# One input slab fewer in block 1: the index keys move into the slab of the last low-rank columns, and a DMA makes their second copy

## The chip, the cores and the metric

The kernel runs on one core of one Trainium2 chip. The metric is the device time of one execution in microseconds. Before the change the median of three executions is 3003.49 us (3001.04 to 3005.55).

## The reference, cut to what matters

Three transformer-like blocks run one after the other on 512 tokens of width 1024, all in fp32. Only the input projection of block 1 and its index scores are touched:

```python
proj = _rms_norm(h, mix_norm[l]) @ w_in[l]
attn_cols, rwkv_cols, gate_cols = _split(proj, (ATTN_IN, RWKV_IN, GATE_IN))
q, k, v, q_idx, k_idx, w_idx = _split(attn_cols, (512, 512, 512, 8 * 64, 64, 8))
...
head_scores = relu(einsum('bqhd,bsd->bqhs', q_idx, k_idx) * 64 ** -0.5)   # one key for all 8 index heads
scores = einsum('bqhs,bqh->bqs', head_scores, w_idx) * 8 ** -0.5
_, sel = top_k(where(causal, scores, -inf), 128)
...
r, k, v, w_lo, a_lo, g_lo = _split(z, (512, 512, 512, 64, 64, 160))       # z: the shifted rwkv_cols
```

The index keys are 64 columns, the index weights 8 columns, and the last of the low-rank columns of the RWKV part (`g_lo` from its 128th on) are 32 columns: 104 columns, which is less than the 128 of one slab.

## The kernel before, in words

Every weight matrix is cut into slabs of 128 x 1024 fp32 (512 KB): 8 blocks of 128 x 128, which give one output tile of 128 columns x 512 tokens. A slab goes through four engines. SyncE's queue loads it into one of four slots (`RING`, L1250), paced by TensorE's count of slabs begun. ScalarE rounds it to its high part (`high_turn`, L1282), GpSimd subtracts to get the low part in four pieces (`low_parts`, L3120), both two slabs ahead (`LOOK`). TensorE then makes 8 x 3 matmuls of 512 columns (`product`, L384 to L386: high x high, high x low, low x high), and ScalarE copies the bank to its tile `W(i)` of the work space.

Block 1's input part has 32 such slabs, p = 0 to 31. `A_TILES` (L341) names the tile that each fills: 0 to 15 (queries, keys, values, index queries), then 30 (index keys, twice: rows 0 to 63 and again rows 64 to 127), then 31 (low-rank columns in rows 0 to 31, index weights in rows 32 to 39, zeros below), then 16 to 29 (the RWKV part). The keys stand twice since a matmul takes both its operands from the same rows: in a tile of index queries the even head lies in rows 0 to 63, the odd head in rows 64 to 127.

From p = 8 on, TensorE, ScalarE and GpSimd run a loop in step (L708, L1541, L3155), with side work between the slabs: sums for the norms of queries and keys (p = 9 to 12), flips of the bias table (p = 13 to 16, L684), transposes of the values (p = 15 and 16, L731), and from p = 18 to 29 (`A_SCORES`) two index scores after each slab (`index_score`, L691). Ahead of the first of them, tile 31 is transposed (L735), and VectorE copies the index weights out of the transposed tile (L2466). VectorE adds the scores up (L2481) and picks the top 128 beside the later slabs (L2495, L2497). Before the last slab the logits of the first attention step are made (L711). After the loop come 32 attention steps, with the block's gate slabs in between (`early_gates`), and the rest of the program, whose slabs follow in one stream. The order on each engine is written out by hand; waits are on semaphores that count.

On ScalarE the turn of p = 16 reads: round a slab, copy the finished bank to its tile (L1544), two flip copies (L1569), two value copies (L1575). The gate stage has the same sequence that the change adds, a copy, a wait for that copy, and a DMA on ScalarE's queue:

```python
act.copy(staging[:, s, :], bank[t % 4][:, :]).then_inc(S("gate_out"), 1)      # L1340
act.wait_ge(S("gate_out"), t + 1)
act.dma_start(gate_place(t), staging[:, s, :]).then_inc(S(f"gate_stored_{s}"), 16)
```

Of the kernel before, what the change touches and what calls it, by code (L numbers as in the profile page):

```python
# [34 lines left out]
P = 128  # L35
# [3 lines left out]
DC = D // P  # L39
HD = 64  # L40
RING = 4
SLAB = DC
LOOK = 2
# [110 lines left out]
def program(nc, a, out):  # L154
    ctx = ExitStack()
    with ctx:
# [40 lines left out]
        def W(i, n=1):  # L197

            if i >= NW:
                g, k = divmod(i - NW, DC)  # L200
                return (x_raw if g else xh_plain)[:, k:k + n, :].rearrange("p c t -> p (c t)")
            return work[:, i * T:(i + n) * T]
# [48 lines left out]

        stream = [("w_in_a", 0, 32, DC), ("w_gates1", 0, 16, DC), ("w_merge1", 0, 8, 0), ("w_out1", 0, DC, DC)]
        stream += feed_forward("w_gu", 2, "w_down1", PARTS1)
# [86 lines left out]

        A_TILES = list(range(16)) + [30, 31] + list(range(16, 30))  # L341
        A_ALONE, A_SUMS, A_FLIPS, A_VALUES, A_SCORES = 8, range(9, 13), range(13, 17), (15, 16), range(18, 30)
        PICKS, PICKS_ALONE = TOPK // 8, 4
# [20 lines left out]
        def _(pe):  # L364
            n = Count()
# [155 lines left out]
            def turn(parts, b, who, row=0):  # L521

                if last[b]:
                    pe.wait_ge(*last[b])
                for in_, at in parts:
                    m, f = in_.shape[0], in_.shape[-1]
                    ins = pe.transpose(bank[b][0:f, at:at + m], in_, ident[row:row + m, row:row + m])  # L527
                ins.then_inc(psum_for[who], hand(b, who))
                return last[b]
# [157 lines left out]
            def index_score(i, h):  # L687

                r = slice(HD * (h % 2), HD * (h % 2) + HD)
                pe.wait_ge(*last[4 + h % 2])  # L690
                pe.matmul(bank[4 + h % 2][:, 0:(i + 1) * P], W(12 + h // 2)[r, i * P:(i + 1) * P],  # L691
                          W(30)[r, 0:(i + 1) * P], start=True, stop=True)\
                    .then_inc(psum_for["act"], hand(4 + h % 2, "act"))
                scored.append(handed["act"])
# [12 lines left out]

            for p in range(A_ALONE, 32):  # L708
                if p == 31:
                    mark("attention")  # L710
                    logits(0)  # L711
# [20 lines left out]
                if p in A_SCORES:  # L732
                    if p == A_SCORES[0]:
                        pe.wait_ge(*last[A_TILES.index(31) % RING])
                        turn([(W(31)[:, t * P:(t + 1) * P], t * P) for t in range(NT)], 4, "dve")  # L735
                    g = 2 * A_SCORES.index(p)
                    for e in range(2):
                        index_score(1 + (g + e) // 8, (g + e) % 8)
# [531 lines left out]
        def _(act):  # L1270
# [269 lines left out]

            for p in range(A_ALONE, 32):  # L1541
                high_turn()
                act.wait_ge(psum_for["act"], n.next(psum_for["act"]))
                act.copy(W(A_TILES[p]), bank[p % RING][:, :]).then_inc(evac, n.up(evac))  # L1544
                if p == A_ALONE:
                    bias_table()
# [1554 lines left out]
        def _(pool):  # L3101
# [52 lines left out]
            pool.dma_start(cst[:, 4 * P:NCST], a["cst"][:, 4 * P:NCST]).then_inc(S("const_ready"), 16)  # L3154
            low_parts(LOOK + 32 - RING)  # L3155
            pool.wait_ge(S("const_ready"), 16)
# [145 lines left out]
def arrays_of(i):  # L3302
# [16 lines left out]
    tiles += [_tile(w, slice(rk + c * P, rk + (c + 1) * P)) for c in range(14)]  # L3319
    tiles += [_odd(w, [(0, 2048, 64), (64, 2048, 64)]), _odd(w, [(0, rk + 14 * P, 32), (32, 2112, 8)])]  # L3320
    A["w_in_a"] = _slabs(tiles[:16] + tiles[30:] + tiles[16:30], 1)
# [90 lines left out]
```

## Time and profile before

| | |
|---|---|
| executions | 3001.04, 3003.49, 3005.55 us |
| the profiled execution | 3006.18 us, its span 3004.4 us |
| busy: TensorE / GpSimd / VectorE / ScalarE | 96% / 50% / 43% / 38% |
| mean granted TensorE clock | 0.978 of full |
| slabs in the program / in block 1's input part | 442 / 32 |

The span runs from the first instruction to the last; the execution's own time is 1.78 us longer. Busy time of TensorE is modelled: matmuls are pipelined, a single one shows 0.39 us while the next begins 0.227 us after it, so the distance between starts is what a matmul costs.

### The profile page before, as it was taken

How to read it: one execution, taken by the hardware profiler on the slowest of the kernel's cores; microseconds unless marked ns; L12 is line 12 of the kernel's file. 1: busy time of each engine (PE TensorE's matmuls, PEld its weight loads, DVE VectorE, ACT ScalarE, POOL GpSimd, SP SyncE). 2: the span in 40 equal slices, each digit the busy share in tenths (PEclk: the TensorE clock that was granted, in tenths of full speed). 3: DMA queues.
4: the chain of work that ended last, by engine and by line, in shares of the span. 5: the costliest groups of instructions: out<-in, count | busy, mean ns of one | idle time of the engine just before them, and what ended most of it. 6: DMA issues, size and time to landing. Idle time of an engine off the chain costs nothing.

```text
span 3004.4 us, 41096 instructions
## 1 busy us (share of the span) xinstructions
PE 2879.0 (96%) x15572; PEld 2296.6 (76%) x15572; DVE 1281.2 (43%) x2029; ACT 1153.7 (38%) x1685; POOL 1511.7 (50%) x1883
## 2 busy tenths in 40 slices
PE   7999989899999999999999999989999988999998
PEld 6776668788888886788888887858777676888886
DVE  4066574554212555632362226051476733562222
ACT  4534532443222427444432224343544424442222
POOL 5445521356555674647575554515326314665653
PEclk9999999999999999999999999989999898999999
DMA  4322100233333432336322322312212104422232
GB/s 139 101 85 89 64 26 3 92 120 98 98 93 97 140 106 83 109 108 207 116 95 98 99 98 86 125 39 91 67 60 91 50 27 145 170 96 94 98 98 84
DMA packets 80675, 284.17 MB, mean 95 GB/s; under 512 B 8969, under 2 KB 9097, under 8 KB 79745
## 3 DMA queue, kind: packets, MB, share of 16 engines
q1 hardware_dynamic: 66240, 236.36, 24.5%
q10 hardware_dynamic: 13296, 41.97, 3.7%
q0 software_dynamic: 976, 3.56, 0.4%
q8 instruction: 117, 1.92, 0.3%
q14 instruction: 46, 0.37, 0.0%
HBM read 260.86 MB, written 20.99 MB: 94 GB/s over the span
## 4 chain that ended last, share of the span: by engine, by line
PE 55%; POOL 19%; issue 17%; DVE 5%; ACT 4%; POOLq 0%; DMA 0%; ACTq 0%; SPq 0%; DVEq 0%
POOL slab_r L3120 19%; PE bank L384 14%; PE bank L386 14%; PE bank L385 14%; PE bank L633 2%; PE bank L610 1%; PE bank L517 1%; PE bank L704 1%; PE bank L1108 1%; PE bank L527 1%; PE bank L752 1%; PE bank L1032 1%; PE bank L943 1%; DVE work L2771 1%; PE bank L1137 0%
## 5 line engine op out<-in xcount | busy, mean ns | idle before, releaser
L3120 POOL TENSOR_TENSOR slab_r<-slab,slab_high 128x256 fp32r<-128x256 f32 x1768 | 1410.9, 830 | 1271.1 <-ACT slab_high L1282 1264.5
L384 PE MATMUL bank<-xh,slab_high 128*128 128x512 f32 x2256 | 906.3, 402 | 14.0 <-POOL slab_r L3120 13.9
L386 PE MATMUL bank<-xh,slab_r 128*128 128x512 f32 x2256 | 882.8, 391 | 0.0
L385 PE MATMUL bank<-x_raw_r,slab_high 128*128 128x512 f32 x2064 | 807.9, 391 | 0.0
L1282 ACT CAST slab_high<-slab 128x1024 fp32r<-128x1024 f32 x442 | 462.8, 1047 | 432.6 <-DMA slab<-in_w_down 209.9
L385 PE MATMUL bank<-work_r,slab_high 128*128 128x512 f32 x1376 | 537.6, 391 | 0.0
L384 PEld LDWEIGHTS bank<-xh,slab_high 128*128 128x128 f32 x2256 | 426.7, 189 | 132.8 <-issue 25.4
L386 PEld LDWEIGHTS bank<-xh,slab_r 128*128 128x128 f32 x2256 | 425.7, 189 | 90.3
L384 PE MATMUL bank<-work_r,slab_high 128*128 128x512 f32 x1184 | 466.4, 394 | 23.1 <-DMA cst<-in_cst 15.5
L386 PE MATMUL bank<-work_r,slab_r 128*128 128x512 f32 x1184 | 462.5, 391 | 0.0
L385 PEld LDWEIGHTS bank<-x_raw_r,slab_high 128*128 128x128 f32 x2064 | 390.5, 189 | 81.0 <-issue 3.9
L385 PEld LDWEIGHTS bank<-work_r,slab_high 128*128 128x128 f32 x1376 | 259.4, 189 | 55.0 <-issue 1.7
L384 PEld LDWEIGHTS bank<-work_r,slab_high 128*128 128x128 f32 x1184 | 223.3, 189 | 73.5 <-DMA cst<-in_cst 15.5
L386 PEld LDWEIGHTS bank<-work_r,slab_r 128*128 128x128 f32 x1184 | 223.4, 189 | 46.6
L2286 DVE TENSOR_TENSOR work<-work,bank 128x512 f32 x64 | 44.0, 688 | 285.4 <-PE bank L386 285.4
L1443 ACT ACTIVATE work<-bank 128x512 f32<-128x512 f32 x56 | 33.6, 600 | 221.3 <-PE bank L386 221.3
L2334 DVE TENSOR_TENSOR work<-work 128x512 f32 (+1 forms) x56 | 41.3, 737 | 164.0 <-ACT work L1443 164.0
L2296 DVE TENSOR_TENSOR work_r<-work,work_r (+1 forms) x86 | 89.4, 1040 | 9.0
L1381 ACT ACTIVATE work<-work 128x512 f32<-128x512 f32 x48 | 30.4, 634 | 158.6 <-DVE work L2278 158.6
L2278 DVE TENSOR_TENSOR work<-work,bank 128x512 f32<-128x512 f32 x48 | 33.0, 688 | 129.6 <-PE bank L386 129.6
L2391 DVE TENSOR_TENSOR work<-work,bank 128x512 f32<-128x512 f32 x56 | 38.4, 687 | 112.1 <-ACT work L1794 93.4
L2354 DVE TENSOR_TENSOR work<-work,bank 128x512 f32 x20 | 13.8, 688 | 159.9 <-PE bank L386 159.9
(465 smaller groups left out, 2774.4 us busy)
## 6 DMA issues: line engine op xcount, KB each, us to landing
slab<-in_w_down SPq DMA_DIRECT2D x88, 512.0 KB, 3.4
slab<-in_w_up SPq DMA_DIRECT2D x64, 512.0 KB, 3.4
slab<-in_w_gates SPq DMA_DIRECT2D x56, 512.0 KB, 3.5
slab<-in_w_merge SPq DMA_DIRECT2D x48, 512.0 KB, 4.1
slab<-in_w_gu SPq DMA_DIRECT2D x44, 512.0 KB, 3.6
slab<-in_w_in_a SPq DMA_DIRECT2D x32, 512.0 KB, 3.6
gates<-staging ACTq DMA_DIRECT2D x56, 256.0 KB, 2.1
slab<-in_w_out SPq DMA_DIRECT2D x24, 512.0 KB, 3.5
```

Source lines behind the costliest of these rows:

```text
L384: first = pe.matmul(bank[b][:, :], wh, mh, start=start, stop=False)
L385: pe.matmul(bank[b][:, :], wh, ml, start=False, stop=False)
L386: end = pe.matmul(bank[b][:, :], wl, mh, start=False, stop=stop)
L633: ins = pe.matmul(bank[b][r, at(q)], W(lhs)[r, part(4 * hf + q)], W(rhs)[r, part(4 * hf + q)], start=True, stop=True)
L1282: act.copy(slab_high[:, slot, :], slab[:, slot, :]).then_inc(S("slab_high"), 1)
L1443: act.activation(W(56 + b), bank[b][:, :], ACT.Relu).then_inc(evac, 1)
L2278: dve.tensor_tensor(X(c), X(c), bank[c % RING][:, :], ALU.add).then_inc(evac, n.up(evac))
L2286: return dve.tensor_tensor(t, t, bank[b][:, :], ALU.add)
L2296: dve.tensor_tensor(low, raw, plain(high), ALU.subtract).then_inc(S("hidden_split"), 1)
L2334: dve.tensor_tensor(dyn(low, i * RING + (first + b)), W(56 + b), W(56 + b), ALU.mult)\
L2391: dve.tensor_tensor(o, W(sg + nb * (j % 2) + g), bank[b][:, :], ALU.mult)\
L3120: low = pool.tensor_tensor(slab_low[:, slot, at], slab[:, slot, at], plain(slab_high[:, slot, at]), ALU.subtract)
```

## The change

The slab of the index keys goes. The 64 key columns are put into the columns 64 to 127 of the slab of tile 31, so that after its matmuls the keys lie in rows 64 to 127 of tile 31, where the odd heads read them. For the even heads ScalarE, after copying the bank to tile 31, waits for that copy and issues a DMA that copies rows 64 to 127 of tile 31 to rows 0 to 63 of tile 30 (128 KB). TensorE waits for that DMA before the first index score. The loop has 31 slabs; the scores stand after slabs 17 to 28, one slab earlier in the loop.

```diff
-        stream = [("w_in_a", 0, 32, DC), ...
+        stream = [("w_in_a", 0, 31, DC), ...
-        A_TILES = list(range(16)) + [30, 31] + list(range(16, 30))
-        A_ALONE, A_SUMS, A_FLIPS, A_VALUES, A_SCORES = 8, range(9, 13), range(13, 17), (15, 16), range(18, 30)
+        A_TILES = list(range(16)) + [31] + list(range(16, 30))
+        A_SLABS = len(A_TILES)
+        A_ALONE, A_SUMS, A_FLIPS, A_VALUES, A_SCORES = 8, range(9, 13), range(13, 17), (15, 16), range(17, 29)
...
 def index_score(i, h):
-                          W(30)[r, 0:(i + 1) * P], start=True, stop=True)\
+                          W(30 + h % 2)[r, 0:(i + 1) * P], start=True, stop=True)\
...
-            for p in range(A_ALONE, 32):
-                if p == 31:
+            for p in range(A_ALONE, A_SLABS):
+                if p == A_SLABS - 1:
                     mark("attention")
                     logits(0)
...
                         turn([(W(31)[:, t * P:(t + 1) * P], t * P) for t in range(NT)], 4, "dve")
+                        pe.wait_ge(S("index_keys"), n.next(S("index_keys"), 16))
...
-            for p in range(A_ALONE, 32):
+            for p in range(A_ALONE, A_SLABS):
                 high_turn()
                 act.wait_ge(psum_for["act"], n.next(psum_for["act"]))
                 act.copy(W(A_TILES[p]), bank[p % RING][:, :]).then_inc(evac, n.up(evac))
+                if A_TILES[p] == 31:
+                    act.wait_ge(evac, n.own(evac))
+                    act.dma_start(W(30)[0:HD, :], W(31)[HD:P, :]).then_inc(S("index_keys"), 16)
...
-            low_parts(LOOK + 32 - RING)
+            low_parts(LOOK + A_SLABS - RING)
...
-    tiles += [_odd(w, [(0, 2048, 64), (64, 2048, 64)]), _odd(w, [(0, rk + 14 * P, 32), (32, 2112, 8)])]
+    tiles += [_odd(w, [(0, rk + 14 * P, 32), (32, 2112, 8), (64, 2048, 64)])]
```

Two places show what moved. The first is TensorE's order from the end of the 17th slab of the loop's count (p = 16, bank 0) to the first index scores (bank 4 and 5). A line of three dots stands for the 22 products between the first and the last of a slab. Before:

```order
L386 MATMUL bank0<-xh,slab_r_51 128x512
L684 MATMUL bank6<-work,cst 128x512 [waits evac_by_act]
...
L384 MATMUL bank1<-xh,slab_high 128x512 [waits evac_by_act,slab_split]
...
L386 MATMUL bank1<-xh,slab_r_51 128x512
L384 MATMUL bank2<-xh,slab_high 128x512 [waits evac_by_act,slab_split]
...
L386 MATMUL bank2<-xh,slab_r_51 128x512
L527 MATMUL bank4<-cst,work 128x128 [waits evac_by_act]
L527 MATMUL bank4<-cst,work 128x128 x3
L691 MATMUL bank4<-work 128x256 [waits evac_by_dve]
L691 MATMUL bank5<-work 128x256 [waits evac_by_act]
```

And now (the line numbers are one higher):

```order
L387 MATMUL bank0<-xh,slab_r_51 128x512
L685 MATMUL bank6<-work,cst 128x512 [waits evac_by_act]
...
L385 MATMUL bank1<-xh,slab_high 128x512 [waits evac_by_act,slab_split]
...
L387 MATMUL bank1<-xh,slab_r_51 128x512
L528 MATMUL bank4<-cst,work 128x128 [waits evac_by_act]
L528 MATMUL bank4<-cst,work 128x128 x3
L692 MATMUL bank4<-work 128x256 [waits evac_by_dve,index_keys]
L692 MATMUL bank5<-work 128x256 [waits evac_by_act]
```

One slab of 24 products stands between the end of p = 16 and the transposes of tile 31, where there were two, and the first score waits for the DMA too.

The second place is ScalarE's turn of p = 16, as it is now (bank 0 is the slab's, banks 6 and 7 the flips', 4 and 5 the values'):

```order
L1284 CAST slab_high<-slab 128x1024 [waits slab_landed_2]
L1546 COPY work<-bank0 128x512 [waits psum_for_act]
L1549 DMA work<-work 64x512 [waits evac_by_act]
L1574 COPY work<-bank6 128x512 [waits psum_for_act]
L1574 COPY work<-bank7 128x512 [waits psum_for_act]
L1580 COPY work<-bank4 128x512 [waits psum_for_act]
L1580 COPY work<-bank5 128x512 [waits psum_for_act]
```

Before, the row of the DMA was not there. The bank of p = 16 was that of the index keys then (tile 30), and is that of tile 31 now.

## Rows read from the trace of the kernel before

**Rows 1.** The page's busy times, and the core's span and clock:

```profile
PE 2879.0 (96%) x15572; PEld 2296.6 (76%) x15572; DVE 1281.2 (43%) x2029; ACT 1153.7 (38%) x1685; POOL 1511.7 (50%) x1883
core 0: 3004.4 us, clock 0.978
```

**Rows 2.** Busy time by stretch, then clock, DMA share, GB/s:

```profile
130.00:140.00 10.00, 10.00 (x49) 8.21 (x48) 0.00 (x0) 4.33 (x7) 4.30 (x7) 1.00 0.30 101
200.00:210.00 10.00, 10.00 (x43) 6.59 (x42) 8.90 (x22) 4.17 (x8) 3.30 (x5) 1.00 0.17 52
350.00:360.00 10.00, 10.00 (x44) 5.93 (x45) 5.32 (x13) 5.91 (x11) 3.44 (x4) 1.00 0.17 65
```

**Rows 3.** TensorE's waits from 60 to 420 us: total, times, longest:

```profile
PE bank L576 <- DVE work L2412: 4.4, 1, 4.4
PE bank L384 <- POOL slab_r L3120: 2.3, 1, 2.3
PE bank L815 <- issue: 1.5, 1, 1.5
PE bank L752 <- ACT work L1603: 0.6, 1, 0.6
PE bank L691 <- DVE small L2466: 0.3, 1, 0.3
```

**Rows 4.** TensorE's timeline around the two slabs: start, duration, instruction:

```profile
128.65 1.88 PE L684 MATMUL bank<-work,cst 128*128 128x512 f32 x4
130.37 1.04 PE L527 MATMUL bank<-cst,work 128*128 128x128 f32 x8
131.16 0.48 PE L384 MATMUL bank<-xh,slab_high 128*128 128x512 f32 x1
...
136.71 0.39 PE L384 MATMUL bank<-xh,slab_high 128*128 128x512 f32 x1
136.94 0.39 PE L385 MATMUL bank<-x_raw_r,slab_high 128*128 128x512 f32 x1
...
142.16 0.60 PE L527 MATMUL bank<-cst,work 128*128 128x128 f32 x4
143.04 0.70 PE L691 MATMUL bank<-work 64*128 64x256 f32 x4 [0.28 <-DVE small L2466]
```

**Rows 5.** ScalarE's timeline of the turns p = 16 and 17:

```profile
128.85 0.58 ACT L1544 COPY work<-bank 128x512 f32<-128x512 f32 x1 [3.85 <-PE bank L386]
129.71 0.58 ACT L1569 COPY work<-bank 128x512 f32<-128x512 f32 x1 [0.28 <-PE bank L684]
132.00 1.07 ACT L1282 CAST slab_high<-slab 128x1024 fp32r<-128x1024 f32 x1
136.91 0.59 ACT L1544 COPY work<-bank 128x512 f32<-128x512 f32 x1 [3.84 <-PE bank L386]
```

**Rows 6.** ScalarE's timeline at the first gate sent out (L1340, L1342):

```profile
245.06 0.59 ACT L1340 COPY staging<-bank 128x512 f32<-128x512 f32 x1
245.68 0.33 ACTq L1342 DMA_DIRECT2D gates<-staging  x1
```

**Rows 7.** Landing of that DMA, and the DMA view: count, KB each, median us:

```profile
DMA to landing us min/median/max: 2.0/2.1/5.0
gates<-staging ACTq DMA_DIRECT2D x56, 256.0 KB, 2.1
work<-x_kept ACTq DMA_DIRECT2D x2, 2048.0 KB, 11.1
```

**Rows 8.** GpSimd's timeline, the splits of slabs p = 18 and 19:

```profile
125.08 2.82 POOL L3120 TENSOR_TENSOR slab_r<-slab,slab_high 128x256 fp32r<-128x256 f32 x4 [4.92 <-ACT slab_high L1282]
133.15 2.82 POOL L3120 TENSOR_TENSOR slab_r<-slab,slab_high 128x256 fp32r<-128x256 f32 x4 [5.25 <-ACT slab_high L1282]
```

**Rows 9.** VectorE's timeline, two adds of scores of the last query block:

```profile
209.73 1.54 DVE L2481 SCALAR_TENSOR_TENSOR work<-work,small 128x512 f32<-128x512 f32 x2 [0.20 <-ACT work L1538]
216.47 1.54 DVE L2481 SCALAR_TENSOR_TENSOR work<-work,small 128x512 f32<-128x512 f32 x2 [0.19 <-ACT work L1538]
```

**Rows 10.** TensorE's timeline at a fall of its clock:

```profile
379.60 0.39 PE L386 MATMUL bank<-xh,slab_r 128*128 128x512 f32 x1
382.29 0.50 PE L384 MATMUL bank<-xh,slab_high 128*128 128x512 f32 x1 [2.30 <-POOL slab_r L3120]
...
383.34 0.60 PE L385 MATMUL bank<-x_raw_r,slab_high 128*128 128x512 f32 x1
383.74 0.63 PE L386 MATMUL bank<-xh,slab_r 128*128 128x512 f32 x1
384.17 0.63 PE L384 MATMUL bank<-xh,slab_high 128*128 128x512 f32 x1
...
386.73 0.42 PE L384 MATMUL bank<-xh,slab_high 128*128 128x512 f32 x1
```

More of the change, by code:

```diff
@@ L250, in program @@
         AHEAD_M, AHEAD_L, IN_GDN, FIRST_D = 16, 16, (16, 16), 12
-        stream = [("w_in_a", 0, 32, DC), ("w_gates1", 0, 16, DC), ("w_merge1", 0, 8, 0), ("w_out1", 0, DC, DC)]
+        stream = [("w_in_a", 0, 31, DC), ("w_gates1", 0, 16, DC), ("w_merge1", 0, 8, 0), ("w_out1", 0, DC, DC)]
         stream += feed_forward("w_gu", 2, "w_down1", PARTS1)
```

## The prediction

> **What bounds the kernel now.** I read the busy times first. TensorE is busy 96% of the span, the next engine, GpSimd, half of it [rows 1]. An average says little of one place, so the second view is the busy time by stretches of 10 us, from the removed slab to the end of the attention: in the three shown TensorE is busy 10.00 of 10 us at the full granted clock, while VectorE goes from nothing to 8.90 us and ScalarE and GpSimd stay under 6 us [rows 2]. The third view asks what TensorE waited for from 60 to 420 us: under 10 us in all, the largest 4.4, and of the two places that the change touches one wait of 0.3 us, for VectorE's copy of the index weights [rows 3]. So the engine whose work is cut is the engine that sets the pace there, and the others follow it.
>
> **The slab that goes.** TensorE begins slab p = 18 at 136.71 us and turns to the transposes of tile 31 at 142.16 us [rows 4]. Between them lie 24 matmuls and nothing else, so a slab in the middle of the stream costs 142.16 - 136.71 = 5.45 us, or 0.227 us a matmul, which is the distance of the two starts that are shown (136.71, 136.94). The slab behind the flips and transposes took 136.71 - 131.16 = 5.55 us, 0.1 us of it for the change of shape [rows 4]; that change of shape stays, since one slab still stands there. I take 5.45 us. From below it could be worth nothing (the case below in which something else sets the pace), from above 5.55 us.
>
> With the slab go one load of 512 KB, one rounding (1.07 us on ScalarE), one split (2.82 us on GpSimd) and one copy of a bank (0.59 us) [rows 5, 8]. They lie beside TensorE's work and count for nothing. That they are no bound is seen in the lead: the split of slab 18 ends at 125.08 + 2.82 = 127.90 us, 8.8 us before TensorE begins that slab [rows 4, 8].
>
> **The DMA that comes.** ScalarE's sequence of copy, wait, issue is in the trace already, at the gates: the copy begins at 245.06 and lasts 0.59 us, the issue follows at 245.68 and takes 0.33 us [rows 6]. At p = 16 the copy runs from 128.85 to 129.43 us [rows 5], so the DMA is issued at about 129.46 and ScalarE is free at 129.79. Its next copy, of a flip, began at 129.71 us after an idle 0.28 us [rows 5], so it starts some 0.1 us later (0.4 at most, if nothing of the idle time absorbs it). Queued behind it are the flip copies, the value copies and a rounding; ScalarE then idles 3.84 us before the next bank is ready, and the rounding feeds a GpSimd that idled 5.25 us [rows 5, 8]. The banks of these copies are not written again before the slab p = 17 is through. Cost: nothing; if that cover were gone, 0.4 us.
>
> **The wait that comes.** TensorE now needs the keys before the first index score. In the times of the trace, with one slab in place of two, it reaches the transposes at 136.71 us, and the first score is held by VectorE's copy of the index weights anyway, 143.04 - 142.16 = 0.88 us after that, so at 137.59 us [rows 4]. That is 137.59 - 129.46 = 8.1 us after the issue. No transfer from SBUF to SBUF is in the trace. The nearest row is the gates' DMA, on the same queue, twice as large, with the data leaving SBUF: 2.0 to 5.0 us to landing over its 56 issues, 2.1 in the median [rows 7]. The farthest is ScalarE's 2 MB load, 11.1 us [rows 7]. I take 2.1 us, as the nearest: the keys are there 6 us early, and at 5.0 us still 3.1 us early. Cost nothing, upper end 11.1 - 8.1 = 3.0 us. Behind the wait stand the first score and everything on TensorE.
>
> **What moves earlier.** Scores, top-k and attention all begin one slab sooner, and keep the slabs between them: 12 slabs carry the 24 scores as before, one slab stands between the last score and the first logits. What the scores need is early: in this stretch VectorE was idle until the copy of the index weights, as its 0.00 us from 130 to 140 shows [rows 2]. Late next could be VectorE: beside the scores of the last query block it idles only 0.19 to 0.20 us in 6.74 us (216.47 - 209.73) [rows 9]. But the 6.74 us between two turns are one slab and two scores, and stay. In the attention, TensorE is still at 10.00 of 10 at 350 us [rows 2], and the largest waits that follow, 4.4 us for VectorE and 2.3 us for GpSimd [rows 3], are for engines that themselves wait on what TensorE made or began, so they shift as a whole. SyncE loads by TensorE's count of slabs begun, and every slab behind lies in the slot before its old one, at no cost.
>
> **The sum.** -5.45 + 0 + 0 = -5.45 us. On the profiled execution 3006.18 us becomes 3000.73. That execution lies 2.69 us above the median of the three runs, so for the median I say 3003.49 - 5.45 = 2998.04, **2998.0 us**, 0.18% less. About 0.2% (6.0 us, so below 2997.5 us) is what a measurement of this kernel can tell from no change, and the forecast stands just inside.
>
> **The clock.** The mean granted clock is 0.978 [rows 1]. With only two levels, 1.2 and 2.4 GHz, this says that the lower one held for 2 x 0.022 x 3004 = 132 us. One fall is shown: TensorE idled 2.30 us, went on at 382.29, and from 383.34 to 386.73 us the distance of starts is 0.43 instead of 0.227 us [rows 10]. Eight matmuls in 3.39 us in place of 1.81 us: one such stretch costs 1.6 us. The change puts every later pause 5.45 us earlier, so which pauses are followed by a fall may differ. The three runs of the one program already spread over 4.5 us, about three such stretches.
> The Trainium skill, "TensorE: Matmul & The Clock Gate", section "What's actually happening", says that the window of activity behind the clock is free-running and does not start anew with a kernel. By that rule each execution draws its own alignment, the spread of the runs holds this already, and the sum stays at 2998.0 us. If instead the grid were tied to the program's start, the shift would move the sum by the same amount in every run, by some 1.6 us for each stretch. The spread of the three runs fits the rule, and does not prove it.
>
> **The rivals.**
> *Fewer or more falls of the clock.* One or two stretches less give 2998.0 - 1.6 = 2996.4 or 2994.8 us, faster by over 0.2%; one or two more give 2999.6 or 3001.2 us. For it speaks the spread of the runs; against it that only the net number counts, and that the median of three dampens it. I give fewer 0.17 and more 0.11; fewer is the larger since I count under it also what other stalls of issuing may go with the shift, such as the 1.5 us in rows 3.
> *The slab is hidden.* If VectorE's picks set the pace of the scores and of the attention, and not TensorE, removing a slab only makes TensorE wait: 3003.5 us. For it speaks VectorE's 0.2 us of idle time [rows 9]; against it that it does idle, that it waited for the scores, and that TensorE's waits show none for it [rows 3]. 0.06.
> *The keys come late.* The DMA shares its engines with the slab loads, and TensorE, with all that follows, stands at the first score. It decides from a landing of 8.1 us on; from 8.1 + 5.45 = 13.6 us the change is slower than before, from 19.6 us by over 0.2% (over 3009.5 us). With the 11.1 us of ScalarE's largest load it would be 2998.0 + 3.0 = 3001.0 us. For a late landing speaks that no such transfer was seen here; against it that 56 landings of twice the size took 5.0 us at most [rows 7]. 0.04, half of it slower by over 0.2%.
> *The change doesn't do what it says.* TensorE's order has 24 products fewer and one DMA more, so I give it nothing.
>
> **How the numbers follow.** The forecast has 0.62. It stands 0.55 us from the bound, and the median of three runs that spread over 4.5 us is uncertain by more than that, so I put 0.22 of it below the bound and 0.40 above. Faster by over 0.2%: 0.22 + 0.17 = 0.39. Slower: 0.02. The rest, 0.40 + 0.11 + 0.06 + 0.02 = 0.59, is within 0.2%. The range takes in two stretches of the clock on either side and the upper end of the wait: 2998.0 - 3.5 = 2994.5 to 2998.0 + 3.5 = 3001.5 us. Left out are the hidden slab, the late keys beyond 3.5 us, and some of the clock's tails, under 0.2 together.
>
> **What would show it.** Right, if: the loop has one slab less; the transposes of tile 31 stand about 137 us and the first score at 137.6, held by VectorE's copy or not at all; the key DMA is issued near 129.5 us and lands by 135; ScalarE's first flip copy starts 0.1 to 0.4 us later; the first logits and the end of the attention stand 5.4 to 5.5 us earlier, and so does the end of the span but for the clock's share. Wrong, if TensorE shows a wait for the DMA at the first score, if ScalarE's turns of p = 16 or 17 make TensorE wait, if new waits for VectorE stand in the scores or the attention, or if the 5.45 us are there at the first logits and gone at the end.

## The result, and the profile after

The kernel after takes **2991.82 us** in the median of 7 executions (2989.48 to 2999.8), beside 3002.76 us for the kernel before on the same chip: a ratio of 0.9967, with an interval of 0.9955 to 0.9978. That is 0.33% faster, where 0.18% was forecast, and 2991.82 lies below the predicted range of 2994.5 to 3001.5 us. The profiled execution took 2991.51 us. Of all the executions that follow one ran slow, in one_block (3120.54 us at a granted clock of 0.882), and the means leave it out. About twice the predicted saving was there, so the question is where the other half came from.

The page's busy times and the core's line of the kernel after, to lay beside [rows 1]:

```profile
PE 2863.9 (96%) x15548; PEld 2284.5 (76%) x15548; DVE 1282.7 (43%) x2029; ACT 1151.6 (39%) x1683; POOL 1511.1 (51%) x1879
core 0: 2989.7 us, clock 0.982
```

TensorE has 24 matmuls less, 5.45 us by the prediction's working, but 15.1 us less busy time. The mean granted clock went from 0.978 to 0.982, and a matmul that runs at the lower level counts as longer. So the rows point to the clock before any stretch is looked at.

TensorE's timeline of the kernel after, around the one slab that is left behind the flips (compare [rows 4]):

```profile
131.14 0.48 PE L385 MATMUL bank<-xh,slab_high 128*128 128x512 f32 x1
...
136.70 0.60 PE L528 MATMUL bank<-cst,work 128*128 128x128 f32 x4
137.67 0.70 PE L692 MATMUL bank<-work 64*128 64x256 f32 x4 [0.38 <-DVE small L2471]
```

The transposes of tile 31 begin at 136.70 instead of 142.16 us, and the first score at 137.67 instead of 143.04, held as before by VectorE's copy of the index weights and not by the DMA.

ScalarE's timeline at the turn p = 16, with the new issue in its second row (compare [rows 5, 6]), and the DMA view of 128 to 134 us:

```profile
128.83 0.59 ACT L1546 COPY work<-bank 128x512 f32<-128x512 f32 x1 [3.84 <-PE bank L387]
129.44 0.53 ACTq L1549 DMA_DIRECT2D work<-work  x1
130.01 1.12 ACT L1574 COPY work<-bank 128x512 f32<-128x512 f32 x2 [0.60 <-PE bank L685]
```

```profile
work<-work ACTq DMA_DIRECT2D x1, 128.0 KB, 2.3
```

The issue takes 0.53 us where 0.33 was taken from the gates; the flip copies start 0.30 us later. The keys land 2.3 us after the issue, at about 131.7 us, 6 us before the first score.

TensorE's waits of the kernel after from 60 to 420 us (compare [rows 3]):

```profile
PE bank L577 <- DVE work L2417: 4.5, 1, 4.5
PE bank L385 <- POOL slab_r L3125: 2.3, 1, 2.3
PE bank L518 <- DVE work L2602: 1.9, 1, 1.9
PE bank L817 <- issue: 1.5, 1, 1.5
PE bank L754 <- ACT work L1608: 0.6, 1, 0.6
PE bank L692 <- DVE small L2471: 0.4, 1, 0.4
```

No wait for a DMA is among them. One row has grown: 1.9 us for VectorE at L518. In the kernel before it is the sixth row of the same view:

```profile
PE bank L517 <- DVE work L2597: 0.2, 1, 0.2
```

It answers to the fall of the clock at 383 us in the kernel before [rows 10]: with the fall, TensorE arrived there 1.6 us later and hardly waited; without it, it waits. Behind this wait the kernel after is 5.40 us ahead, so that fall cost nothing.

**Where the rest lies.** I laid the starts of all of TensorE's matmuls side by side, one kernel against the other, in order. From the removed slab on, the kernel after is 5.4 to 5.6 us ahead. Up to about 2490 us the lead changes by more than a few tenths only where one of the two runs at the lower clock, or waits for what it then must wait for. All stretches at the lower level together last 131 us before and 110 us after (sums of the trace's records of the granted clock, in these two profiles). The largest single step stands near 480 us. TensorE's timeline there, first of the kernel before:

```profile
477.29 1.15 PE L576 MATMUL bank<-cst,work 64*64 64x64 f32 x32 [1.00 <-DVE work L2412]
478.72 1.83 PE L610 MATMUL bank<-work 64*64 64x64 f32 x32 [0.28 <-POOL work L3141]
480.48 1.97 PE L838 MATMUL bank<-work 64*128 64x64 f32 x16
482.38 3.67 PE L842 MATMUL bank<-work,x_raw 128*128 128x64 f32 x16
```

and of the kernel after, the same instructions:

```profile
472.97 1.15 PE L577 MATMUL bank<-cst,work 64*64 64x64 f32 x32 [1.00 <-DVE work L2417]
474.40 1.15 PE L611 MATMUL bank<-work 64*64 64x64 f32 x32 [0.28 <-POOL work L3146]
475.48 1.11 PE L840 MATMUL bank<-work 64*128 64x64 f32 x16
476.52 2.00 PE L844 MATMUL bank<-work,x_raw 128*128 128x64 f32 x16
```

The pause ahead is 1.00 us in both, for the same VectorE instruction. Behind it the kernel before runs its groups in 1.83, 1.97 and 3.67 us, the kernel after in 1.15, 1.11 and 2.00: the lower level against the full one. This one place gives 4.3 us.

### The profile page after: what moved, and what is told of

The parts are those of the page before. It is cut to its first block, busy times and chain, and to the rows that moved or that the text cites. A ratio compares the mean times of both kernels' runs of the same rounds, so it can differ in the third digit from the quotient of the medians.

```text
span 2989.7 us, 41038 instructions
## 1 busy us (share of the span) xinstructions
PE 2863.9 (96%) x15548; PEld 2284.5 (76%) x15548; DVE 1282.7 (43%) x2029; ACT 1151.6 (39%) x1683; POOL 1511.1 (51%) x1879
## 3 DMA queue, kind: packets, MB, share of 16 engines
q8 instruction: 117, 1.92, 0.3%
## 4 chain that ended last, share of the span: by engine, by line
PE 71%; POOL 11%; issue 10%; DVE 4%; ACT 4%; DMA 0%; ACTq 0%; POOLq 0%; SPq 0%; DVEq 0%
PE bank L385 20%; PE bank L387 19%; PE bank L386 19%; POOL slab_r L3125 10%; PE bank L634 2%; PE bank L611 1%; PE bank L518 1%; PE bank L705 1%; PE bank L1110 1%; PE bank L754 1%; PE bank L528 1%; PE bank L1034 1%; PE bank L945 1%; DVE work L2776 1%; PE bank L817 0%
## 5 line engine op out<-in xcount | busy, mean ns | idle before, releaser
L385 PEld LDWEIGHTS bank<-xh,slab_high 128*128 128x128 f32 x2248 | 424.6, 189 | 131.7 <-issue 25.4
```

The costliest lines, as they stand in the source:

```text
L385: first = pe.matmul(bank[b][:, :], wh, mh, start=start, stop=False)
```

## The experiments

The theories, by the letters that the expectations use: A, where TensorE's later work stands in time decides which falls of the clock come; B, the falls don't care for that; C, the removed work of the other engines, or the new way of the keys, brings the rest; D, the first seven executions were lucky. Four more came up on the way: E, the 32nd slab makes TensorE wait somewhere; F, the place of the later slabs in the ring of four matters; G, whatever goes with the 32nd slab other than its products; H, the place of data in DRAM. Means below are over all executions but the slow one, with their standard error. The kernel before was run again beside the others, in six groups on five chips: 3003.5 ± 0.3 us over 142 executions, with means of 3002.8 to 3004.0 us in the groups, so that means of different groups can be laid side by side.

**The same kernels again.** after_again and after_more are the kernel after, before_again the kernel before, all without an edit.

> The changed kernel itself, timed again beside the others, so that points of one chip are compared. Theory A and C: 2992 to 2994 us in the mean, 10 to 11 us below the kernel before the change. Theory D (the extra 4.5 us were the luck of few runs): about 2998.3 us, 5.45 us below.

Measured: 2991.93 us, ratio 0.9966 (0.9953 to 0.9979).

> The kernel after, unchanged, on the same chip as the other three, as their measure: 2992 to 2993 us, whatever the theory.

Measured: 2994.84 us, ratio 0.9967 (0.9956 to 0.9979). The median misses its 2992 to 2993, the ratio repeats. The three sets of the kernel after together have a mean of 2993.1 ± 0.6 us (19 executions), 10.4 ± 0.7 below the kernel before. D falls: 18 of the 19 lie below the lowest of the 142. 5.45 us are explained, 4.9 ± 0.7 us are not.

Each execution's record has its mean granted clock, so 2 x (1 - clock) x span is its time at the lower level. It is 123.4 ± 0.8 us in the mean of the kernel before (141 executions; one with a recorded clock of 0.932 is left out) and 109.3 ± 1.8 us in the kernel after. Among those 141, each us more of it goes with 0.29 us more time. At that price the 14.1 us less are worth 4.1 us, an estimate from these rows: most of the 4.9 us is time at the lower level.

> The kernel before, unchanged, for a second profile: 3003 to 3004 us. If the slow read goes with 32 slabs (theory G): the 768 KB of gates for block 3's merge land after 6.2 us or more again and TensorE waits 3 us or more for VectorE. If the slow read was chance: 4.9 to 5.4 us and 1.2 to 1.6 us in some. If only the later work's place in time decides the falls near 480 us (theory A): the stretch of 10.2 us there again where the pause ahead of it lies alike against the falls before it.

Measured: 3005.01 us, ratio 1.0003 (0.9993 to 1.0013). TensorE's timeline near 480 us in this second profile of the kernel before:

```profile
477.90 1.15 PE L576 MATMUL bank<-cst,work 64*64 64x64 f32 x32 [1.00 <-DVE work L2412]
479.33 1.15 PE L610 MATMUL bank<-work 64*64 64x64 f32 x32 [0.29 <-POOL work L3141]
480.41 1.11 PE L838 MATMUL bank<-work 64*128 64x64 f32 x16
481.45 2.00 PE L842 MATMUL bank<-work,x_raw 128*128 128x64 f32 x16
```

The same program, the same pause, 0.6 us from the same place, and no fall behind it. So the largest step between the first two profiles is not a property of the kernel: it comes in some executions of it. Two single profiles overstate what one such place is worth.

**No copy, no wait.** Even heads read rows 0 to 63 of tile 31, which hold no keys:

```
-                          W(30 + h % 2)[r, 0:(i + 1) * P], ...
+                          W(31)[r, 0:(i + 1) * P], ...
-                        pe.wait_ge(S("index_keys"), n.next(S("index_keys"), 16))
-                if A_TILES[p] == 31:
-                    act.wait_ge(evac, n.own(evac))
-                    act.dma_start(W(30)[0:HD, :], W(31)[HD:P, :]).then_inc(S("index_keys"), 16)
```

> The changed kernel without the DMA and without TensorE's wait for it; the even index heads take rows 0 to 63 of tile 31 in place of the keys, so the scores of these heads are left out of the computation as meant, with the same shapes and order. Theory A and B: the copy is hidden, 2991.8 us, within 2 us. Theory C in the form that the new key path gives something: more than 2 us above it. If the DMA and its wait cost something: below 2990 us.

Measured: 2991.4 us, ratio 0.996 (0.9946 to 0.9974); mean 2992.2 ± 1.1, the kernel after's. The DMA, its issue and the wait cost nothing that can be measured, and they bring nothing either: of C only the work of the other engines is left, which is G.

**The products back, on TensorE alone.** The kernel after makes n products of slab p = 17 twice; the other engines' work stays as in the kernel after:

```
+                for k in range(again):
+                    at = slice(k * P, (k + 1) * P)
+                    product(b, (slab_high[:, slot, at], slab_low[:, slot, at]), xnk(k), k == 0, k == again - 1)
...
-                slab_alone(p % RING)
+                slab_alone(p % RING, 8 if p == 17 else 0)
```

with 8 blocks of three products for again24, 6, 4, 2 and 1 for the others.

> The changed kernel with 24 products of the loop's slab p = 17 made twice, on TensorE alone: no load, rounding, split or eviction comes back, and the key DMA stays. TensorE's schedule behind it stands again where it stood before the change. Theory A (the 5.45 us of the slab, and on top of it the alignment of the later pauses to the program's start, which decides after which of them the clock falls): about 3002.8 us, as before the change, 0.9955 to 1.002 of it, and the profile shows the long stretch at the lower level near 479 us again. Theory B (the clock's grid has nothing to do with the program's start): 2991.8 + 5.45 = 2997.3 us, and the falls lie anywhere. Theory C (the extra 4.5 us come from the work that the other engines lost, or from the new key path): 2997.3 us, with falls as in the changed kernel.

> As the kernel with 24 products made twice, with 12 of them: everything behind p = 17 stands 2.72 us later than in the changed kernel. Theory A: the time need not lie on the line between the two; it goes with the falls that the new alignment gives, anywhere from 2991 to 3003 us. Theories B and C: 2991.8 + 2.72 = 2994.5 us.

> The changed kernel with 6 products of p = 17 made twice: behind it all stands 1.36 us later. Theory B: 2992.8 + 1.4 = 2994.2 us. Theory A: not on the line through the points at 0, 12 and 24 in particular; anywhere from 2991 to 3000 us.

> The changed kernel with 18 products of p = 17 made twice: behind it all stands 4.08 us later. Theory B: 2992.8 + 4.1 = 2996.9 us. Theory A: anywhere from 2993 to 3004 us; with the 12-fold point at 2996.5 and the 24-fold at 3001.5 us in the mean, between those two if the dependence is smooth, about 2999 us.

> The kernel after with three products of slab p = 17 made a second time on TensorE (0.68 us), so that TensorE's later work stands against the first instruction as in the kernel before with 3 of 24 products, but with no 32nd slab on any other engine. Theory A (where the later work lies in time decides which falls of the clock come): 2996 to 2997 us, as that kernel took. Theory G (the 32nd slab's load, rounding, split or eviction brings the extra falls): 2992.5 + 0.7 = 2993.2 us.

Measured, with the mean's distance to the kernel after and what the products alone would cost at 0.227 us each:

| kernel | median us | ratio to before | mean - 2993.1 | products alone |
|---|---|---|---|---|
| again3 | 2996.27 | 0.9976 (0.9966 to 0.9986) | 2.3 ± 1.1 | 0.7 |
| again6 | 2995.98 | 0.9977 (0.9968 to 0.9986) | 2.5 ± 1.1 | 1.4 |
| again12 | 2998.14 | 0.9973 (0.9964 to 0.9983) | 3.4 ± 1.1 | 2.7 |
| again18 | 2998.7 | 0.9987 (0.9978 to 0.9996) | 6.3 ± 1.0 | 4.1 |
| again24 | 3001.95 | 0.999 (0.998 to 1.0) | 8.4 ± 1.4 | 5.45 |

All five lie above their products alone, by 0.7 to 3.0 us; one by one that is within two errors or little more. again3, again18 and again24 came out near what A had forecast, and above what the theories beside it had (B, C and, for again3, G). again24 gives back 8.4 of the 10.4 us, with 118.5 ± 2.7 us at the lower level. Part of the 4.9 thus follows the products, about 3.0 ± 1.4.

The profile of again24, whose later work stands where the kernel before has it, has its first five falls where the first profile of the kernel before has them, within 0.1 us (383, 404, 414, 479 and 554 us). That pair is not proof that the place alone decides. Busy time by stretch at the first rise of the clock and at the long fall, of the first profile before, of again24 and of before_again (the x behind TensorE's busy time counts its matmuls; the clock column has no record before the first rise and shows 1.00 there):

```profile
20.00:22.00 2.00, 2.00 (x7) 1.60 (x6) 1.71 (x4) 1.86 (x4) 0.00 (x0) 1.00 0.00 0
479.00:489.00 10.00, 10.00 (x118) 9.65 (x116) 0.98 (x3) 1.86 (x4) 0.89 (x1) 0.50 0.01 3
```

```profile
20.00:22.00 2.00, 2.00 (x7) 1.53 (x7) 1.90 (x4) 1.61 (x4) 0.00 (x0) 1.00 0.00 0
479.00:489.00 10.00, 10.00 (x118) 9.65 (x116) 0.96 (x3) 1.85 (x4) 0.89 (x1) 0.50 0.01 3
```

```profile
20.00:22.00 2.00, 2.00 (x10) 1.60 (x10) 1.97 (x4) 1.56 (x4) 0.00 (x0) 1.00 0.00 0
479.00:489.00 10.00, 9.48 (x186) 8.96 (x186) 2.35 (x6) 3.15 (x8) 2.78 (x3) 1.00 0.01 3
```

Two executions that begin alike (7 matmuls from 20 to 22 us, the first rise at 21.5 us) and have their later work at the same place fall alike. before_again has 10 matmuls there, its first rise stands at 19.6 us, and its falls stand elsewhere. The kernel after also begins with 7, and with its work 5.45 us earlier it falls at 397, 407 and 547 us instead. These four profiles fit a rule by which the place of the work and the execution's own alignment decide together which falls come.

The same 24 products doubled in the fourth slab of the first up-projection of block 3, near 2690 us:

```
+                    for k in range(DC if (stage, j) == ("up3_0", 3) else 0):
+                        at = slice(k * P, (k + 1) * P)
+                        product(j, (slab_high[:, slot, at], slab_low[:, slot, at]),
+                                (WR(high[k]), WR(low[k])), k == 0, k == DC - 1)
```

> The changed kernel with 24 products made twice in the fourth slab of the last feed-forward part (its entry, near 2690 us), behind all of the pauses after which the clock fell except the one at the very end. All theories: 2991.8 + 5.45 = 2997.3 us, since no pause between is moved. If it is 2991.8 or 3002.8 us, an inserted slab does not cost what its matmuls cost.

Measured: 2996.49 us, ratio 0.9975 (0.9965 to 0.9985); mean 2996.6 ± 0.5, only 3.5 ± 0.8 us above the kernel after. The same work late in the program, with little behind it to be moved, costs 4.9 us less than early (8.4 against 3.5, ± 1.4). That speaks for A; but all theories had 5.45 us here, and why it is 2.4 errors below that I can't say.

**The products left out, in the kernel before.** one_block keeps 3 of slab p = 17's 24 products, cut24 also leaves out 3 of slab p = 18's; all 32 slabs are still loaded, rounded, split and evicted:

```
-                for k in range(DC):
+                for k in range(blocks):
...
-                slab_alone(p % RING)
+                slab_alone(p % RING, 1 if p == 17 else DC)
```

and in cut24 the last line is

```
+                slab_alone(p % RING, {17: 1, 18: DC - 1}.get(p, DC))
```

> The kernel before the change, with 3 products in place of 24 in the slab p = 17 (so seven eighths of the sums of the index weights and of the last low-rank columns are left out). Load, rounding, split and eviction of all 32 slabs stay, there is no key DMA; TensorE's schedule behind p = 17 stands 21 x 0.227 = 4.76 us earlier than before the change, 0.68 us later than in the changed kernel. Theory A (alignment of the later pauses to the program's start): near the changed kernel, 2993 us (2991 to 2996). Theory B (a free alignment) and theory C (the other engines' work): 3003.7 - 4.8 = 2998.9 us.

> The kernel before with 3 of the 24 products of slab p = 17 again (21 left out, so that slab's key columns come out incomplete; its load, rounding and split stay), run a second time, because the first had no profile that could be read: it took 2999.3 us where the kernel after took 2992. 21 products are 4.76 us. If TensorE's instructions stand 4.7 to 4.8 us ahead of the before kernel's wherever both run at full clock, to the end of the program, then the slab's work on the other engines costs TensorE nothing, and the rest of the time is in stretches at the lower clock: near 131 us of them as before (theory C), or near 110 us as after (theory A, time about 2993). If the lead outside such stretches is 1 to 2 us, the 32nd slab's rounding or split makes TensorE wait somewhere (theory E), and the row with the wait names the place.

> The kernel before with 24 products left out (21 of slab p = 17 and 3 of slab p = 18, so both slabs' columns come out incomplete), while all 32 slabs are loaded, rounded, split and evicted: TensorE's work of the kernel after, the other engines' work of the kernel before. Theory A: the time of the kernel after, 2992 to 2993 us. Theory G: 2996 us.

Measured: one_block 2999.3 us, ratio 0.9987 (0.9978 to 0.9996); one_block_b 2997.13 us, 0.9977 (0.9968 to 0.9986); together a mean of 2997.6 ± 0.5. cut24 2995.01 us, 0.9971 (0.996 to 0.9981), mean 2995.1 ± 0.7. In one_block_b's profile TensorE stands 4.56 us ahead at 137 us and 7.66 us at the end. It has 7.3 us less at the lower level, worth 3.65 us at most, so at least 4.0 us of lead are left without it: E, which wanted 1 to 2, falls. one_block does not bear A out: A had 2993 us, B and C had 2998.9, and the two runs together save 5.8 ± 0.6 us for products of 4.76, only 1.1 more. cut24 saves 8.4 ± 0.7 where its products are 5.45, so 2.9 us more (its time at the lower level is 114.5 ± 0.8 us), the same as again24 gave from the other side; it lies between A's 2992 to 2993 us and G's 2996. But both pairs with equal products differ: cut24 is 2.0 ± 0.9 above the kernel after, one_block 2.2 ± 1.1 above again3. So G has something for it too: about 2 us seem to go with the 32nd slab and not with its products, each pair by itself at two errors.

**Where the 32nd slab shows.** Between cut24 and the kernel after, TensorE's starts outside of the lower-clock stretches move apart by 1.8 us in all, and 1.7 of it lie in one place, block 3's merge. ScalarE reads 768 KB of gates back (L1730, in the kernel after L1735) and needs them for its sigmoid (L1794, L1799); TensorE's next products wait for what VectorE makes of that. ScalarE's and then TensorE's timeline of the kernel before, first profile:

```profile
2531.73 0.33 ACTq L1730 DMA_DIRECT2D work<-gates  x1
...
2538.13 1.48 ACT L1794 ACTIVATE work<-work 128x1536 f32<-128x1536 f32 x1 [3.20 <-DMA work<-gates]
```

```profile
2540.39 0.65 PE L384 MATMUL bank<-work_r,slab_high 128*128 128x512 f32 x1 [2.98 <-DVE work L2391]
```

of the kernel after:

```profile
2520.28 0.33 ACTq L1735 DMA_DIRECT2D work<-gates  x1
...
2525.18 1.49 ACT L1799 ACTIVATE work<-work 128x1536 f32<-128x1536 f32 x1 [1.69 <-DMA work<-gates]
```

```profile
2527.45 0.50 PE L385 MATMUL bank<-work_r,slab_high 128*128 128x512 f32 x1 [1.20 <-DVE work L2396]
```

From issue to use the read takes 2538.13 - 2531.73 = 6.4 us before and 4.9 us after, and TensorE waits 2.98 against 1.20. In the four profiles with 32 slabs (both of the kernel before, one_block_b, cut24) it is 6.0 to 6.8 us, and TensorE's wait 2.7 to 3.3; in eleven of thirteen kernels with 31 slabs 4.9 to 5.4 us, with 5.9 and 6.4 in the two others (again3 and fill_turns; one profile more than the expectation of pad counts). before_again's 6.0 and 2.7 us just miss what G had asked of it (6.2 and 3).

Two kernels ask for the reason. rotated is the kernel after with each slab one place further round the ring on every engine, so that the later slabs lie where they lay before:

```
-                sp.dma_start(slab[:, slot, :], src).then_inc(landed[slot], 16)
+                sp.dma_start(slab[:, (slot + 1) % RING, :], src).then_inc(landed[slot], 16)
```

and the same on ScalarE, GpSimd and TensorE. pad (and pad_b, the same again) is the kernel after with a 32nd slab in DRAM that nothing reads, so that nothing but the place of data in DRAM can differ (no trace shows the addresses):

```
-    A["w_in_a"] = _slabs(tiles[:16] + tiles[30:] + tiles[16:30], 1)
+    A["w_in_a"] = _slabs(tiles[:16] + tiles[30:] + tiles[16:30] + tiles[:1], 1)
```

> The kernel after with every slab one place further round the ring of four, on all engines, so that the slabs behind block 1's first stage lie where they did in the kernel before; nothing else differs. If the place of a slab matters to the time (theory F): 2996 to 2998 us, as the kernels with 32 slabs, and more stretches at the lower clock than 110 us. If it does not (A, C, E): 2991.5 to 2993.5 us and the same stretches as after within 10 us.

> The kernel after, with a 32nd slab at the end of block 1's weights in DRAM that no instruction reads, so that all that lies behind these weights in DRAM lies where it did in the kernel before. In the profiles so far the read of 768 KB of gates for block 3's merge lands after 6.4 to 6.8 us in all three kernels with 32 slabs, and after 4.9 to 5.4 us in ten of twelve kernels with 31 (5.9 and 6.4 in the two others); TensorE then waits 3.0 to 3.3 us for VectorE against 1.2 to 1.6 us, and behind the long wait a stretch at the lower clock follows. Theory H (the place of the data in DRAM makes that read slow): landing over 6.2 us, the wait over 2.5 us, time 2995 to 2996 us. If not H: landing 4.9 to 5.4 us, wait 1.2 to 1.6 us, time 2992 to 2994 us.

> The kernel after with the unread 32nd slab in DRAM a second time, for a second profile. Theory H (the place of the data in DRAM makes the read of gates for block 3's merge slow): that read lands after 6.0 us or more again, TensorE waits 2.5 us or more for VectorE behind it, and the time is 2994 to 2996 us. If the slow read of the first profile was chance: 4.9 to 5.4 us, a wait of 1.2 to 1.6 us, 2992 to 2994 us.

Measured: rotated 2993.54 us, ratio 0.9973 (0.9962 to 0.9984), a wait of 1.3 us in the merge: F falls. pad 2994.18 us, 0.9969 (0.9957 to 0.9981); pad_b 2994.11 us, 0.9971 (0.9961 to 0.998). ScalarE's, then TensorE's timeline of pad:

```profile
2519.01 0.33 ACTq L1735 DMA_DIRECT2D work<-gates  x1
...
2525.57 1.48 ACT L1799 ACTIVATE work<-work 128x1536 f32<-128x1536 f32 x1 [3.35 <-DMA work<-gates]
```

```profile
2527.82 0.50 PE L385 MATMUL bank<-work_r,slab_high 128*128 128x512 f32 x1 [3.18 <-DVE work L2396]
```

6.6 us and 3.18 us, and in pad_b 6.5 and 3.1: the slow read is back in both profiles, though no engine has an instruction more than in the kernel after. Behind the longer wait the clock falls. Busy time by stretch in 4 us of the same products, of pad and then of the kernel after (the third number from the right is the granted clock):

```profile
2528.00:2532.00 4.00, 4.00 (x12) 3.13 (x13) 3.08 (x4) 0.09 (x1) 3.71 (x4) 0.58 0.93 377
```

```profile
2528.00:2532.00 4.00, 4.00 (x19) 3.29 (x18) 2.70 (x4) 0.00 (x0) 3.40 (x4) 1.00 0.99 396
```

12 matmuls at 0.58 against 19 at 1.00. Over all readable profiles the same holds: a fall follows in the seven where this wait is 2.6 us or more, fill_turns among them, and in none of the twelve where it is 2.2 us or less. Together the read and the fall are 3.3 us between these two profiles. The time over all executions shows less of it: pad and pad_b have a mean of 2994.2 ± 0.5 us (20), 1.1 ± 0.8 above the kernel after; pad's median lies between H's 2995 to 2996 us and the 2992 to 2994 without H. So the added slab is shown to go with the slow read and the wait, by six profiles of six with 32 slabs in DRAM against two of thirteen that were near them, but for the time over all executions H is not shown: 1.1 ± 0.8 us is little more than its error.

**Pauses filled.** Products of 512 columns of constants by constants, whose results nothing reads, go into pauses of TensorE ahead of the turns of block 1's chunks: four into the first pause in fill (bank 4), two into the first and one into each of the others in fill_turns (the turn's own bank):

```
-            def turn_start(x, first):
+            def turn_start(x, first, fill=0):
...
+                if fill and last[first]:
+                    pe.wait_ge(*last[first])
+                for _ in range(fill):
+                    pe.matmul(bank[first][:, :], ones, C("level", 0, T), start=True, stop=True)
```

> The kernel after with four extra products of 512 columns (constants by constants, result unused) on TensorE in its pause of 4.45 us ahead of the first turn of block 1's chunks (404.82 to 409.27 us), where TensorE waits for VectorE anyway. If falls of the clock come from such pauses: the stretch at the lower clock that begins at 407.1 us (6.8 us long, 3.4 us of lost time) is gone, the first lower-clock stretches are otherwise as after, and the time is about 2989 us. If the pause does not decide: the stretch stays, time 2992 to 2993 us. If the extra products run past the pause, TensorE's first product of the turn starts later than 409.3 us.

> The kernel after with products of 512 columns (constants by constants, result overwritten by the next product in the same bank) in TensorE's pauses ahead of the turns of block 1's four chunks, where it waits for VectorE: two in the pause of 4.45 us, one in each of the three of about 1 us (436.9 and 472.0 us among them). If the pause near 472 us decides whether the long stretch at the lower clock behind it comes (10.2 us in the kernel before and in the kernel with one filled pause): no such stretch, no execution above 2997 us, median about 2990 us. If pauses do not decide: 2992 to 2994 us with the same spread as after. If a product runs past its pause, the turn behind it starts later by at most 0.5 us, three times.

Measured: fill 2994.18 us, ratio 0.9969 (0.9959 to 0.9979), executions from 2988.91 to 2999.09; fill_turns 2993.86 us, 0.9971 (0.9962 to 0.998), from 2988.62 to 3004.77. TensorE's timeline of fill at the first turn:

```profile
404.67 5.94 PE L572 MATMUL bank<-cst 128*128 128x512 f32 x8
410.54 1.15 PE L581 MATMUL bank<-cst,work 64*64 64x64 f32 x32
411.74 1.15 PE L615 MATMUL bank<-work 64*64 64x64 f32 x32
```

and of rotated, which fills nothing:

```profile
408.54 1.97 PE L577 MATMUL bank<-cst,work 64*64 64x64 f32 x32 [3.96 <-DVE work L2417]
410.30 1.92 PE L611 MATMUL bank<-work 64*64 64x64 f32 x32
```

In both the clock falls at 402.4 us. In rotated it stays down to 412.6 us, in fill only to 409.2 us, and the turn's groups take 1.15 us instead of 1.97 and 1.92. But the fill itself ran partly at the lower level and past the pause, so the turn begins 2.0 us later, and its second group ends no earlier. Another fall stood near 474 us in this profile that the kernel after did not have. fill's 2989 us missed. fill_turns has no fall in the turn's place; its median did not move and one execution reached 3004.77, so its two forecasts (2990, none over 2997) both missed. Neither beats the kernel after. So one fall was shorter when its pause was filled, in one profile; that filling pauses pays is not shown.

## Why the prediction was wrong

*What bounds it.* Right. TensorE sets the pace, and the whole slab arrived as time: 136.70 against 142.16 us, and a lead of 5.4 to 5.6 us up to the first falls.

*The slab, 5.45 us.* Right in size and sign; it is about half of the 10.4 us. The rival that the slab is hidden is refuted by the same rows.

*DMA, issue, wait: nothing.* Right. 2.3 us to landing for 2.1 taken, 0.53 us of issue for 0.33 taken, 0.30 us of delay for 0.1 (0.4 at most), and no_copy gives the same time. The keys do not come late.

*The clock.* This is the step that failed. The prediction took it that each execution draws its own alignment, that the spread of the runs therefore holds the effect, and that "the sum stays at 2998.0 us"; it gave 0.17 to fewer falls, priced at one or two stretches of 1.6 us, and cut the range there. The first half is what the runs show: between two executions of the kernel before, the fall behind one and the same pause of 1.00 us came and did not come (1.83 against 1.15 us for the same group). The Trainium skill, "TensorE: Matmul & The Clock Gate", section "What's actually happening", has the window free-running. The two profiles of the kernel before agree with it: 7 against 10 matmuls begin from 20 to 22 us. The term that was put at nothing is the one that failed: the time at the lower level went from 123.4 to 109.3 us in the mean, worth some 4.1 us, so the clock's term was about that and not 0. It is not the luck of a few executions: 18 of 19 lie below all 142 of the kernel before. About 2.9 us of the rest follow the products (again24 from the one side, cut24 from the other; one_block has only 1.1), nearly two of the prediction's stretches. Why the mean moves with them is not shown. If each execution drew its alignment quite evenly, and the later work only moved as a whole, the rates of its falls would stay as they were, as the prediction said; so either the draw is not even or something else changed with the products. In the rows the price of one place also ranged from nothing (near 383 us, where a wait for VectorE takes up what the fall would have cost) to 4.3 us (near 480 us), so that "some 1.6 us for each stretch" was no bound.

*What moves earlier: "at no cost".* The second half of the miss. The prediction costed the slabs behind as unchanged since they only lie one slot earlier. The slots indeed cost nothing (rotated). But with the slab gone from DRAM the read of gates in block 3's merge, 2400 us later, became 1.5 us quicker, a 3 us wait of TensorE became 1.2, and the fall behind it went; with an unread slab put back there, all three were as before. Nothing of that place was looked at, and no rival spoke of it. By the pairs with equal products it is worth about 2 us, by pad 1.1 ± 0.8.

The sum from the runs is 5.45 + 2.9 + 2.0 = 10.35 us, against 10.4 ± 0.7 measured; the two last terms come from cut24, which splits the rest of the difference, so their sum is no independent test. again24 and one_block against again3 gave 3.0 and 2.2 for them.

What stays open: why the mean time at the lower level fell by a tenth, and so which change would gain and which lose; why late24 costs less than its products; why the read is slower with the other place in DRAM; and whether pad's 1.1 us is all of the 2.0 that go with the 32nd slab.

## What to carry to other kernels

A cut of 5 us early in a program of 3000 us can change the later falls of the clock: of TensorE's time at the lower level (here 123 us in the mean) a tenth went, worth some 4 us beside the cut's 5.45, and the range must hold that in both directions. When a change alters the size of a tensor in DRAM, look at all the waits on DMAs in the trace, not only at those near the edit. And compare kernels by many executions: one pair of profiles named a 4.3 us place that a second profile of the same kernel did not have.

## What the runs showed of the hardware that was not expected

The same read of 768 KB took 4.9 to 5.4 us in eleven profiles and 5.9 to 6.8 us in eight, and went to the slow side in both profiles when 512 KB of unread data were added to block 1's weights in DRAM. Behind it TensorE's clock fell after a wait of 2.6 us or more in seven profiles of seven, and after 2.2 us or less in none of twelve. A DMA of 128 KB from SBUF to SBUF on ScalarE's queue took 0.53 us to issue, against 0.33 us for the gates' 256 KB from SBUF to DRAM, and landed after 2.3 us. And extra work on TensorE did not cost its own length of 5.45 us: 24 products near 2690 us cost 3.5 ± 0.8 us, 24 in the first stage 8.4 ± 1.4, each in one run.
